# PSUM operands for the powers, a place of their own for the rotation tables, and a new order of table work in a mixer layer

### What is the reference?

```python
def mixer_block(x, ...):
    xn = rmsnorm(x, norm_mix_g)
    u_ssm, v_a, v_b, g_a, g_b = split(xn @ w_in)          # 1024, 1024, 1024, 2048, 2048 columns
    y_s, new_re, new_im = s5_scan(u_ssm, ...)             # 64 groups, 64 complex states each
    gl = gelu(y_s) @ w_ssm_glu
    y_a = gl[..., :2048] * sigmoid(gl[..., 2048:])
    v = v_a * sigmoid(v_b)
    y_b, new_buf = conv_branch(v, ...)                    # width 31; new_buf: the last 30 rows of v
    m = sigmoid(g_a) * y_a + sigmoid(g_b) * y_b
    return x + m @ w_out, new_re, new_im, new_buf

def s5_scan(u, s, lam, log_dt, b, c, d_skip):             # h[t] = a h[t-1] + bb u[t], y = Re(c h) + d u
    dt = exp(log_dt); a = exp(lam * dt); bb = (a - 1) / lam * b
    ...
# then hier_moe: a router, two experts of 32 for each token, and a final rmsnorm
```

### What was edited?

The angles, powers and coefficients take operands from PSUM: the constants from bank 4, where they were turned, the angles in bank 6, copies of a and t1 beside them. The masked copies of c, and one square, go from VectorE to ScalarE, and the masks are made first. EI moves to the place at 42504, and ER and EI have a semaphore of their own (`e_out`). GpSimd's first two low halves wait for x_low. c is loaded ahead of U's second and third block. The second `tables` and ScalarE's part of it go ahead of the last pair of V blocks, and the stores of `keep_k` ahead of the first gate block. The last 30 rows of v are turned in the first turn of the scan instead of ahead of it. The first block of the GLU weights is loaded in the last turn. The diff, cut:

```diff
-        ER, EI, DECS = SG, SG + 2304, 28712
+        ER, EI, DECS = SG, 42504, 28712
...
-            for b in (1, 2):
-                load(U_PLAN[b], slots.use(U_PLAN[b]), cols(w_in, b * 256, 256), 256)
             sp.wait_ge(sem("sq1"), NT)
             for h, name in enumerate(("c_re", "c_im")):
                 sp.dma_start(at(CR + 512 * h, KC, PS), i_[name][0].rearrange("(t g) h p -> (g h) t p", g=8))\
                     .then_inc(sem("c_in"), 16)
+            for b in (1, 2):
+                load(U_PLAN[b], slots.use(U_PLAN[b]), cols(w_in, b * 256, 256), 256)
...
+            sp.wait_ge(sem("e_out"), 32)
...
-            sp.wait_ge(sem("tab_out"), 16 * (2 + 2 * KC + KC + 4 * T4))
-            sp.wait_ge(sem("dec_out"), 32)
+            sp.wait_ge(sem("tab_out"), 16 * (2 * KC + KC + 4 * T4))
             sp.wait_ge(sem("v_done"), 4)
...
             for ct in range(KC):
+                if ct == KC - 1:
+                    load(2, glu_fill[0], cols(i_["w_ssm_glu"][0], D, 512), 512)
...
-                load(2, f[0] + i, cols(glu, i * 512 + D, 512), 512)
+                if i > 0:
+                    load(2, f[0] + i, cols(glu, i * 512 + D, 512), 512)
...
-            for b in range(4):
+            for half in range(2):
+                po.wait_ge(sem("x_low"), 2 * half + 2)
+                low_half(w_high, U_PLAN[0], half, half)
+            for b in range(1, 4):
                 low(w_high, U_PLAN[b], b)
...
-                pe.wait_ge(sem("cpad"), half + 1)
+                pe.wait_ge(sem("cpad"), 4 * (half + 1))
                 if half == 0:
-                    pe.wait_ge(sem("cv_out"), 1)
+                    pe.wait_ge(sem("rot_built"), 2)
...
-                if i == 3:
-                    tables(1)
                 if i > 0:
                     pe.wait_ge(sem("v_done"), i)
                 split_products(w_high, V_PLAN[1], i * 2 + (V_AT + 1), KD, 256, x_high, x_low, [pb[:, c, 0:N] for c in range(2)])
-
-            pe.wait_ge(sem("v_done"), 4)
-            pe.wait_ge(sem("vb_out"), 4)
-            pe.wait_ge(sem("bt_out"), 16)
-            pe.wait_ge(sem("k_out"), 4)
-            for g, t0 in enumerate((TP, VW - PAD)):
-                for c in range(KC):
-                    last = pe.transpose(pb[0:PAD, 4 + 2 * g + c // 4, (c % 4) * P:(c % 4 + 1) * P],
-                                        vp[:, c, t0:t0 + PAD], ident)
+                if i == 2:
+                    tables(1)
...
+            def last_rows(part):
+
+                for g, t0 in enumerate((TP, VW - PAD)):
+                    for c in range(4):
...
+                elif n == 0:
+                    pe.wait_ge(sem("v_done"), 4)
+                if n == 1 or n == 2:
+                    pe.wait_ge(sem("vout_copied"), n)
...
-            pe.wait_ge(sem("vout_copied"), 2)
+            pe.wait_ge(sem("k_out"), 4)
+            pe.wait_ge(sem("bt_out"), 16)
...
+                if ct == 0:
+                    pe.wait_ge(sem("vb_out"), 4)
+                    last_rows(0)
...
+                if ct == 0:
+                    pe.wait_ge(sem("g_out"), 1)
+                    last_rows(1)
...
-                act.wait_ge(sem("xt_t"), 4 * j + 4)
-                act.activation(xt[:, 12:16, j * TOK:(j + 1) * TOK], pb[:, 3, 0:4 * TOK].rearrange("p (k n) -> p k n", n=TOK), ACT.Copy)\
-                    .then_inc(sem("xt_act"), 1)
+                act.wait_ge(sem(f"tile_in{j}"), 32 if j == NT - 1 else 16)
                 if j > 0:
                     act.wait_ge(sem("sq1"), j)
                 act.activation(at(UJ, D, rows=TOK), at(XNAT, NT, D, rows=TOK)[:, j, :], ACT.Square,
                                accum_out=at(RROW, NT, rows=TOK)[:, j:j + 1]).then_inc(sem("sq1"), 1)
+                act.wait_ge(sem("xt_t"), 4 * j + 4)
+                act.activation(xt[:, 12:16, j * TOK:(j + 1) * TOK], pb[:, 3, 0:4 * TOK].rearrange("p (k n) -> p k n", n=TOK), ACT.Copy)\
+                    .then_inc(sem("xt_act"), 1)
...
+            def pad_c(half):
+
+                if half == 0:
+                    act.wait_ge(sem("c_in"), 32)
...
+                else:
+                    act.wait_ge(sem("c_t"), 1)
+                for h in range(2):
+                    src = at(CR + 512 * h, KC, PS)[:, 4 * half:4 * half + 4, :]
+                    for n in range(2):
+                        act.activation(at(CPAD + 512 * h, 4, P)[:, :, PS * n:PS * n + PS], src, ACT.Copy,
+                                       scale=at(PAR + 1 + 2 * h + n, 1)).then_inc(sem("cpad"), 1)
...
+            act.activation(pb[:, 5, 0:32], at(SPA + 32, 32), ACT.Exp, scale=4.0).then_inc(sem("exp_done"), 1)
             act.wait_ge(sem("phase_in"), 2)
             act.wait_ge(sem("cache_out"), 1)
-            act.activation(pb[:, 7, 0:256], at(SPA + 608, 256), ACT.Sin).then_inc(sem("sines"), 1)
-            act.activation(at(SPA + 352, 256), at(SPA + 608, 256), ACT.Sin, scale=0.5).then_inc(sem("sines"), 1)
+            act.activation(at(SPA + 352, 256), pb[:, 6, 0:256], ACT.Sin, scale=0.5).then_inc(sem("sines"), 1)
+            act.activation(pb[:, 7, 0:256], pb[:, 6, 0:256], ACT.Sin).then_inc(sem("sines"), 1)
+            act.wait_ge(sem("sines"), 2)
+            act.activation(at(SPA + 608, 256), at(SPA + 352, 256), ACT.Square).then_inc(sem("sines"), 1)
+            pad_c(0)
...
-            act.wait_ge(sem("rot_built"), 2)
-            for h in range(2):
-                act.dma_start(tab_dram[:, :, T_E + N * h:T_E + N * h + N].rearrange("t p x -> p t x"), at(ER + 2304 * h, KC, N))\
-                    .then_inc(sem("tab_out"), 16)
+            act.wait_ge(sem("rot_built"), 3)
+            for h, rot in enumerate((ER, EI)):
+                act.dma_start(tab_dram[:, :, T_E + N * h:T_E + N * h + N].rearrange("t p x -> p t x"), at(rot, KC, N))\
+                    .then_inc(sem("e_out"), 16)
+            pad_c(1)
             u_rows(3)
...
+            keep_c(1)
             next_vb(3)
-            keep_c(1)
+            turned(1)
             v_gates(3)
-            turned(1)
+            keep_k()
             high(w_high, g_slot[0], g_fill[0], G_AT)
-            keep_k()
...
+            def keep_rows(part):
+                act.wait_ge(sem("state_t"), part + 1)
+                act.activation(vout[:, :, 512 * part:512 * part + 512], pb[0:PAD, 2 * (1 - part):2 * (1 - part) + 2, :], ACT.Copy)\
+                    .then_inc(sem("vout_copied"), 1)
...
+                if ct == 0:
+                    keep_rows(0)
...
-            high_half(w_high, GLU_PLAN[0], glu_fill[0], 0, 2 * GLU_AT)
+                if ct == 0:
+                    keep_rows(1)
+                    act.wait_ge(sem("vout_copied"), 2)
+                    act.dma_start(o_["conv_p"][0, 0], vout[:, 0, :]).then_inc(sem("vout"), 16)
+                    act.dma_start(o_["conv_s"][0, 0], vout[:, 1, :]).then_inc(sem("vout"), 16)
...
+            high_half(w_high, GLU_PLAN[0], glu_fill[0], 0, 2 * GLU_AT)
...
-            th, kf, ang = at(SPA + 96, 8, 32), at(SPA + 352, 256), at(SPA + 608, 256)
+            pcv = pb[:, 4, 0:472]
+            thf, kf = pb[:, 6, 0:256], at(SPA + 96, 256)
             sn, cs = (pb[:, 7, 256 * n:256 * n + 256].rearrange("p (k r) -> p k r", r=PAIRS) for n in range(2))
-            lr, li = cv[:, c_lr:c_lr + 32], cv[:, c_li:c_li + 32]
+            lr, li = pcv[:, c_lr:c_lr + 32], pcv[:, c_li:c_li + 32]
...
+            for part in (TWO_PI_1, TWO_PI_2, TWO_PI_3):
+                chain(v.scalar_tensor_tensor(thf, kf, -part, thf, ALU.mult, ALU.add))
+            v.tensor_scalar(thf, thf, 3.1415925, -3.1415925, ALU.min, ALU.max).then_inc(sem("phase_in"), 1)
...
+            mag4 = pb[:, 5, 0:32].unsqueeze(2)
+            step(v.tensor_copy(decs[:, :, 1:NCP], mag4.to_broadcast([P, PAIRS, NCP - 1])))
+            v.tensor_copy(decs[:, :, NCP + 1:NC], mag4.to_broadcast([P, PAIRS, NC - NCP - 1])).then_inc(sem("rot_built"), 1)
+
+            dve.wait_ge(sem("sines"), 3)
+
+            chain(v.tensor_scalar(pb[:, 7, 256:512], at(SPA + 608, 256), -2.0, 1.0, ALU.mult, ALU.add))
...
+            t1, t2, den, nr = pb[:, 6, 256:288], at(SPA + 864, 32), at(SPA + 896, 32), at(SPA + 928, 32)
...
+            a1 = [pb[:, 6, 320 + 32 * h:352 + 32 * h] for h in range(2)]
+            for h, x in enumerate((cs, sn)):
+                step(v.tensor_tensor(ak[:, h, 0, :], mag, x[:, 0, :], ALU.mult))
+                step(v.tensor_tensor(a1[h], mag, x[:, 0, :], ALU.mult))
             done()
             for n in range(1, T4):
-                product(ak[:, 0, n, :], ak[:, 0, n - 1, :], ak[:, 0, 0, :], ak[:, 1, n - 1, :], ak[:, 1, 0, :], ALU.subtract)
-                product(ak[:, 1, n, :], ak[:, 0, n - 1, :], ak[:, 1, 0, :], ak[:, 1, n - 1, :], ak[:, 0, 0, :], ALU.add)
+                product(ak[:, 0, n, :], ak[:, 0, n - 1, :], a1[0], ak[:, 1, n - 1, :], a1[1], ALU.subtract)
...
+            p_r, p_i = pcv[:, c_sr:c_sr + 32], pcv[:, c_si:c_si + 32]
```

(133 more changed lines are left out.)

### What did one profiled run look like?

One profiled execution on the slowest core, in us unless ns is written; L12 is line 12 of the kernel. 1 busy time (PEld: TensorE's weight loads), 2 busy tenths in 40 slices (PEclk: granted clock), 3 DMA queues, 4 the chain that ended last, 5 costly groups with the idle time before them and its releaser, 6 DMA issues.

```text
span 1472.7 us, 23536 instructions
## 1 busy us (share of the span) xinstructions
PE 1273.6 (86%) x9906; PEld 1162.8 (79%) x9906; DVE 642.1 (44%) x1063; ACT 376.0 (26%) x437; POOL 528.6 (36%) x167
## 2 busy tenths in 40 slices
PE   4959497599999969979999869999999999999920
PEld 4959397599999969979899658787787878878820
DVE  5987580478888802665523552111111111111136
ACT  4412223123233253423233331111111111111113
POOL 3635264266666465766677130000000000000013
PEclk9979798799999989999999979999999999999975
DMA  9848357556654334345446402999999999999973
GB/s 301 207 139 245 130 154 251 190 184 240 230 196 169 108 116 144 134 152 179 170 160 218 144 0 94 404 427 406 410 421 409 413 405 417 415 414 413 334 229 99
DMA packets 149523, 363.34 MB, mean 247 GB/s; under 512 B 30437, under 2 KB 119069, under 8 KB 133495
## 3 DMA queue, kind: packets, MB, share of 16 engines
q1 hardware_dynamic: 130061, 339.76, 62.2%
q10 hardware_dynamic: 18730, 18.01, 3.8%
q0 software_dynamic: 672, 4.72, 1.3%
HBM read 332.66 MB, written 29.80 MB: 246 GB/s over the span
## 4 chain that ended last, share of the span: by engine, by line
PE 60%; DMA 20%; DVE 11%; ACT 3%; issue 2%; ACTq 1%; SPq 1%; POOL 0%; DVEq 0%
PE pb L527 59%; DMA arena<-in_w_exp_up 9%; DMA weights<-in_w_exp_up 5%; DMA weights<-in_w_in 2%; DMA tab_keep<-arena 1%; ACT w_high L932 1%; DMA arena<-slot_rows,arena 1%; DMA weights<-in_w_ssm_glu 1%; DVE arena L1348 1%; ACTq L971 1%; ACTq L1003 1%; PE pb L908 1%; DVE x_low L1300 1%; DVE arena L1837 1%; DVE arena L1845 1%
## 5 line engine op out<-in xcount | busy, mean ns | idle before, releaser
L434 POOL TENSOR_TENSOR w_low<-weights,w_high 128x2048 fp32r<-128x2048 f32 x96 | 452.9, 4730 | 350.3 <-ACT w_high L932 350.3
L527 PE MATMUL pb<-arena 128*64 128x256 f32 (+7 forms) x2722 | 324.2, 325 | 41.8 <-DMA arena<-tab_keep 15.7
L527 PEld LDWEIGHTS pb<-arena 128*128 128x128 f32 (+5 forms) x2722 | 263.5, 169 | 99.1 <-issue 31.3
L932 ACT ACTIVATE w_high<-weights 128x2048 fp32r<-128x2048 f32 x96 | 183.4, 1919 | 436.6 <-PE pb L527 288.1
L479 POOL COPY arena<-arena 128x1024 f32 x31 | 32.5, 1049 | 479.7 <-PE pb L527 479.7
L527 PE MATMUL pb<-x_high,w_high 128*128 128x288 f32 x896 | 134.9, 305 | 11.8 <-ACT arena L965 6.7
L527 PEld LDWEIGHTS pb<-x_high,w_high 128*128 128x128 f32 x896 | 126.7, 197 | 12.5 <-ACT arena L965 6.9
L527 PE MATMUL pb<-x_low,w_high 128*128 128x288 f32 x896 | 130.0, 298 | 3.2 <-DVE x_low L1300 3.2
L527 PE MATMUL pb<-x_high,w_low 128*128 128x288 f32 x896 | 128.2, 296 | 1.0 <-POOL w_low L434 1.0
L527 PEld LDWEIGHTS pb<-x_low,w_high 128*128 128x128 f32 x896 | 123.7, 191 | 3.4 <-DVE x_low L1300 3.4
L527 PEld LDWEIGHTS pb<-x_high,w_low 128*128 128x128 f32 x896 | 122.1, 188 | 1.2 <-POOL w_low L434 1.2
(11 more groups left out here) (280 smaller groups left out, 1425.0 us busy)
## 6 DMA issues: line engine op xcount, KB each, us to landing
weights<-in_w_in SPq DMA_DIRECT2D x28, 2048.0 KB, 9.3
weights<-in_w_exp_gate SPq DMA_DIRECT2D x16, 2048.0 KB, 13.6
weights<-in_w_exp_up SPq DMA_DIRECT2D x16, 2048.0 KB, 18.0
weights<-in_w_exp_down SPq DMA_DIRECT2D x16, 2048.0 KB, 9.6
arena<-in_w_exp_gate SPq DMA_DIRECT2D x16, 2048.0 KB, 13.9
arena<-in_w_exp_up SPq DMA_DIRECT2D x16, 2048.0 KB, 18.4
arena<-in_w_exp_down SPq DMA_DIRECT2D x16, 2048.0 KB, 9.6
weights<-in_w_ssm_glu SPq DMA_DIRECT2D x8, 2048.0 KB, 8.1
```

The lines of the kernel that those rows point to most:

```text
L434: po.tensor_tensor(w_low[:, o:o + 2048], weights[:, o:o + 2048], wh[:, half * 2048:(half + 1) * 2048], ALU.subtract)\
L527: return pe.matmul(out, lhsT, rhs, start=first, stop=last)
L932: act.activation(wh[:, half * 2048:(half + 1) * 2048], weights[:, s * SLOT + half * 2048:s * SLOT + (half + 1) * 2048], ACT.Copy)\
```

### What were the times without the change?

| what | before |
|---|---|
| median of 3 executions (lowest to highest) | 1480.35 us (1479.39 to 1489.34) |
| profiled execution: its own time / its span | 1474.48 us / 1472.7 us |
| busy: PE, DVE, ACT, POOL | 1273.6, 642.1, 376.0, 528.6 us |
| first product with x_low: PE idle before it, ended by DVE x_low L1300 | 3.2 us |

### Did it help?

New time over old: 0.9737, so faster.

The changed kernel takes 1442.39 us (median of 4 executions, 1441.66 to 1443.92) where the kernel before takes 1479.99 (median of 4). The ratio is 0.9737, with a 95% interval of 0.9714 to 0.9761: 37.6 us, or 2.6%, less. The span of the profiled execution fell from 1472.7 to 1440.0 us, by 32.7; the profiled execution of the kernel before was its fastest, so the traces show a little less than the medians.

A forecast was written before the change was run, and what follows sets the result against it. TensorE was taken to bound the kernel up to the scan, except where side work holds it up. Removed or shortened waits, plus 4 us of clock less 2 for v's rows, summed to 50.1 us: 1430 us, range 1412 to 1450.

The forecast's parts named there:

- sum of 50.1 us: All expected savings up to the GLU added together, 10.0 + 16.7 + 3.2 + 3.2 + 4.7 + 10.3 + 4 - 2; nothing changes past it.
- 16.7 us for b's tables: TensorE's wait for b's tables: goes whole, as rotation tables end earlier and build_c no longer awaits their store.
- 10.0 us for the masked c: TensorE's wait for the masked c: goes whole, as the powers end before TensorE wants it.
- The clock term: TensorE up to the GLU: shorter pauses should spare some 4 us of half clock.
- the turning of v's last rows: Turning v's rows between the gates was to cost about 2 us.
- estimate of 20 us for the chain: VectorE's powers: PSUM operands, and c's masks on ScalarE, end them some 20 us earlier.
- The second table point: First table load: its 15.7 us wait shrinks only to about 11, behind the third gate block's 2 MB; 4.7 us saved.
- the GLU block: Copy of the final states: loading this block a turn early leaves about 3 of 13.3 us, saving 10.3.
- the wait of 3.2 us for x_low: TensorE's small wait for x_low: goes whole, 3.2 us saved.
- the way to a slower kernel: ScalarE awaited at every block, weight loads colliding with table stores: about 1483 us; chance of slower by over 1% 0.02.
- The fourth U copy: TensorE's 6.7 us wait there: 3.5 kept, since ScalarE issues stores and makes four copies ahead of it; 3.2 saved.

### Why the prediction came out as it did

The prediction was 1430 us in a range of 1412 to 1450, faster, by a sum of 50.1 us; measured are 1442.4 us, 37.6 less than before. The main cause of the gain is that VectorE's side work comes earlier, so that TensorE's waits of 16.7 us for b's tables and 10.0 us for the masked c are gone. The waits that the prediction named went or shrank, by the mechanisms that it named; the sum was too large because it put at nothing the waits that TensorE meets in their place. Up to the first product for the experts TensorE was busy for 737.2 us before and for 736.8 us after, so nearly all of the lead of 33.4 us there is idle time taken away. Against the sum of 50.1, 16.7 us are missing there. New waits for high parts of weights make up 8.1 us of them and a longer wait for the copies of turned tables 7.0. The clock term, less the turning of v's last rows, was to give 2 us and gave 0.4. The other differences nearly cancel.

- **Main cause, part one: operands in PSUM.** In the powers VectorE, with both inputs in SBUF, stood still for whole subtractions of GpSimd: an operation on 32 elements took 4.42 us beside a subtraction of 4.49, and 0.19 us behind it. The chain of powers ended at 83.1 us before and at 57.3 us after. With only the powers' operands put back into SBUF, single operations on 32 elements took 3.5 to 4.7 us again instead of 0.2, and the kernel took 1451.0 us against 1442.4. With only these operands in PSUM, and nothing else changed, the kernel before went to 1471.0 us. The prediction's estimate of 20 us for the chain was 26 us in the trace.
- The Trainium skill, page "SBUF — State Buffer", sections "Who interferes with whom" and "Summary: rules for kernel authors", says that a VectorE instruction with two SBUF inputs contends with a GpSimd instruction that reads SBUF, the one issued second blocking until the first ends, and that one with at most one SBUF input, outside the two-port modes, doesn't contend. The traces agree: 3.51, 4.66 and 4.55 us beside GpSimd with two SBUF inputs, 0.20 and 0.18 us with one input in PSUM.
- **Main cause, part two: the wait of 16.7 us for b's tables.** The prediction gave it to the earlier rotation tables and to their store, which the build from c no longer awaits. The wait did go, and by more than one way. With the powers in PSUM alone it stayed at 15.7 us; adding EI's own place, with its own semaphore, removed it and brought the kernel to 1456.4 us. In the full change, EI's old place brought no wait back (1444.7 us), because the tables were still ready 2.4 us ahead. Operands of the powers and place together, without the rest, gave a ratio of 0.9813 where the full change gave 0.9737: about 70% of it by the medians (1.87 of 2.63%) and 55% by the traces (18.4 of 33.4 us at the first product for the experts). The angles in PSUM, c's copies and the square on ScalarE, the order of the loads and the later turn of v's rows were not put back alone, so what each is worth isn't shown.
- **The second table point and the GLU block.** The prediction gave 4.7 us to the earlier table point, of the wait of 15.7 us for the first table load. With that point alone put back, the wait grew from 12.3 to 18.5 us and the kernel took 1450.8 us; in the full change that wait fell by 3.4 us. For the final states it gave 10.3 of 13.3 us; 2.3 us and a new wait of 1.7 us for u_low remain, and with the GLU block alone put back, 13.3 us returned and the kernel took 1455.0 us. Both terms were about right. The single effects aren't to be added: where one wait goes, the next is met.
- **The first step that failed: "the 16.7 us go" was counted in full.** In the trace before, that wait had hidden a weight load of 2 MB, which went out at 148.12 us, as the wait began. The two stores that free ScalarE's buffers then held it for only 2.68 us (timeline, 136 to 176 us):

```profile
148.12 0.37 SPq L229 DMA_DIRECT2D weights<-in_w_in  x1
...
170.26 0.34 ACTq L971 DMA_DIRECT2D tab_keep<-arena  x1
...
172.91 1.08 ACT L989 ACTIVATE arena<-pb 128x512 f32<-128x512 f32 x2 [2.68 <-DMA tab_keep<-arena]
```

  Without the wait, TensorE turns the tables just as that load goes out, and the two stores share the DMA engines with it: they held ScalarE for 7.63 us. The first `tables` took 4.1 us longer than before (the lead falls from 26.3 to 22.2 us). With the load held back behind these stores, TensorE's two waits, one in each half, fell from 7.7 and 7.6 us to 2.7 and 1.6, and the experts' first product came 10.2 us earlier. The kernel before had waited 2.7 and 5.6 us there, so the change lost 5.0 us at the first of them and 2.0 at the second.
- The Trainium skill, page "DMA: Bandwidth & Descriptors", section "Queues, rings and completion order", says that the queues of SyncE and ScalarE are rings on the same 16 DMA engines, which serve them in turn, packet by packet. The runs fit this: the same two stores held ScalarE 7.63 us beside the load and 2.67 us with the load held back behind them. That the engines go packet by packet, no run here shows.
- **The second step that failed: the wait of 3.2 us for x_low was to go with nothing in its place.** It went, but the second U block began no earlier (48.87 us against 48.42): VectorE stood 3.30 us in an SBUF-to-SBUF step of the angles, ScalarE put c's copies (1.69 us) ahead of the block's high part, and TensorE waited 4.1 us. This is read from the trace; no run tried it. It is the mildest form of what the prediction named as the way to a slower kernel, ScalarE in front of the blocks. In all, TensorE waited 8.1 us for high parts. The other two of these waits, 0.8 and 3.2 us, are at the second and third V block, which TensorE now reaches before ScalarE has their weights. Ahead of the third block's load, SyncE's list waited 2.5 us for the rotation tables' stores, by the new semaphore (waits of SP, 15 to 210 us):

```profile
SPq L302 <- DMA tab_keep<-arena: 2.5, 1, 2.5
```

  With the powers' operands back in SBUF, TensorE came later and only the 4.1 us were left. No run took that wait out of SyncE's list, so what it costs isn't shown.
- **The fourth U copy and the clock.** Of 6.7 us, 2.1 remain where the prediction kept 3.5. The 4 us for less half clock didn't come: as said, TensorE's busy time fell by 0.4 us only. From 93 to 139 us the granted clock was 0.93 of full; in the V blocks of the kernel before, 108.35 to 148.1 us, it had been 0.96. Pauses remain: behind a wait of 3.2 us at 123 us sixteen products took 4.18 us, at the lower level of 1.2 GHz (granted clock 0.50 from 123 to 127 us), where at 2.4 GHz sixteen take 2.28.

### What carries over to other kernels?

When VectorE and GpSimd work side by side, look in the timeline for small VectorE operations that last as long as a GpSimd instruction, and give each of those with two inputs one input in PSUM. When a wait of the bounding engine is taken away, look at what ran under it: a load that was hidden there will now meet the next stores, so hold it back if it has slack. Before adding up waits, ask for each what TensorE will wait for next when it comes earlier. Undo each part of a change alone before crediting it, and add the parts up only in the order in which they were tried.

### What did the runs show of the hardware?

The prediction spoke of operations with all operands in SBUF; the products that were changed have two inputs. The runs show that a single input in SBUF doesn't always protect: in the changed kernel a copy from SBUF to SBUF on 256 elements took 4.68 us beside a subtraction, and its twin 0.29 us just ahead of it (timeline, 38 to 112 us):

```profile
76.70 0.29 DVE L1433 COPY arena<-arena 128x256 f32<-128x256 f32 x1
76.81 4.63 POOL L437 TENSOR_TENSOR w_low<-weights,w_high 128x2048 fp32r<-128x2048 f32 x1 [1.75 <-ACT w_high L947]
...
76.91 4.68 DVE L1434 COPY arena<-arena 128x256 f32<-128x256 f32 x1
```

The first copy started 0.11 us ahead of the subtraction, the second 0.10 us behind it. Nor does an output in PSUM protect. In the kernel before, a product with both inputs in SBUF and its output in PSUM took 2.10 us beside GpSimd's subtractions and 0.43 us when none ran (timeline, 136 to 176 us):

```profile
136.88 2.10 DVE L1459 TENSOR_TENSOR pb<-arena 128x256 f32<-128x256 f32 x1
...
144.68 0.43 DVE L1459 TENSOR_TENSOR pb<-arena 128x256 f32<-128x256 f32 x1
```

The 33 operations of the powers with an input in PSUM, beside 13.7 us of GpSimd work, had no such stall.
